# An encoder layer on eight cores: opening by single chunks, with modulation a chunk further ahead and GpSimd in the normalisation

**Trace summary.** The page is one execution under the profiler, slowest core; times in us unless marked ns, Lnnn a source line. Parts: engine busy times, 40 slices in busy tenths (PEclk is TensorE's granted clock), DMA queues, the critical chain, the costliest instruction groups (busy, mean ns, idle before and its releaser), DMA issues.

```text
span 571.5 us, 9446 instructions; the slowest of 8 cores (566.6 to 571.5 us)
## 1 busy us (share of the span) xinstructions
PE 543.7 (95%) x3774; PEld 478.9 (84%) x3774; DVE 400.2 (70%) x621; ACT 321.7 (56%) x426; POOL 30.0 (5%) x32
## 2 busy tenths in 40 slices
PE   4989999999999999999999999999989988999995
PEld 1368899888877898899999998888988768999995
DVE  3367766799776574587575854755779568999894
ACT  5633443343325652674736346865996268888871
POOL 0000000000000000001456300000000000000000
PEclk9989999999999999999999999999999999999998
DMA  8969896632340705515422129999699999999951
GB/s 239 341 232 246 241 289 190 182 91 67 111 146 2 235 25 154 167 49 164 142 75 75 73 75 271 334 321 328 240 314 282 334 326 329 334 341 318 341 192 38
DMA packets 21939, 117.90 MB, mean 206 GB/s; under 512 B 2168, under 2 KB 6664, under 8 KB 9096
## 3 DMA queue, kind: packets, MB, share of 16 engines
q1 hardware_dynamic: 21896, 117.30, 64.0%
HBM read 116.76 MB, written 0.53 MB: 205 GB/s over the span
## 4 chain that ended last, share of the span: by engine, by line
PE 67%; DVE 12%; ACT 9%; DMA 7%; issue 3%; SPq 1%; ACTq 0%; DVEq 0%
PE BANK L596 44%; DMA RAW<-in_stream 7%; PE PG L615 4%; DVE LO L543 2%; PE PG L772 2%; ACT HI L985 2%; PE PM L759 2%; PE PG L816 2%; DVE XB L1496 2%; PE PG L789 1%; PE BANK L670 1%; DVE PX L1408 1%; PE PG L837 1%; PE BANK L873 1%; PE PV L615 1%
## 5 line engine op out<-in xcount | busy, mean ns | idle before, releaser
L543 DVE TENSOR_TENSOR LO<-RAW,HI 128x2048 fp32r<-128x2048 f32 x72 | 162.1, 2259 | 32.7 <-ACT HI L985 31.2
L596 PE MATMUL BANK<-HI,HS 128*128 128x256 f32 x880 | 162.2, 286 | 2.2 <-DVE LO L543 1.8
L985 ACT ACTIVATE HI<-RAW 128x2048 fp32r<-128x2048 f32 x72 | 136.0, 1893 | 26.3 <-DMA RAW<-in_stream 13.8
L596 PEld LDWEIGHTS BANK<-HI,HS 128*128 128x128 f32 x880 | 137.0, 192 | 4.7 <-DVE LO L543 2.2
L596 PE MATMUL BANK<-LO,HS 128*128 128x256 f32 x440 | 124.4, 283 | 0.0
L596 PE MATMUL BANK<-HS,HI 128*128 128x512 f32 (+1 forms) x384 | 110.5, 366 | 0.0
L596 PEld LDWEIGHTS BANK<-LO,HS 128*128 128x128 f32 x440 | 84.3, 192 | 0.0
L596 PEld LDWEIGHTS BANK<-HS,HI 128*128 128x128 f32 x384 | 69.7, 188 | 10.3 <-issue 0.2
L596 PE MATMUL BANK<-HS,LO 128*128 128x512 f32 (+1 forms) x192 | 69.6, 362 | 0.0
L1339 DVE CUSTOM_DVE_ANT_0 RAW<-RAW,CB 128x1024 f32<-128x1024 f32 x36 | 44.1, 1224 | 26.3 <-DMA RAW<-in_stream 25.2
L596 PE MATMUL BANK<-HI,H2H 128*128 128x256 f32 x168 | 48.6, 290 | 0.4 <-DVE H2L L1612 0.4
(11 more groups left out here) (293 smaller groups left out, 826.6 us busy)
## 6 DMA issues: line engine op xcount, KB each, us to landing
RAW<-in_stream SPq DMA_DIRECT2D x100, 1024.0 KB, 10.8
XT<-in_xt SPq DMA_DIRECT2D x4, 1024.0 KB, 13.0
BIAS<-in_bias SPq DMA_DIRECT2D x8, 320.0 KB, 8.8
RAW<-in_stream SPq DMA_DIRECT2D x2, 512.0 KB, 5.6
G<-gate_rows SPq DMA_DIRECT2D x2, 512.0 KB, 11.8
CSTG<-in_cst SPq DMA_DIRECT2D x1, 640.0 KB, 6.0
CB<-in_c SPq DMA_DIRECT2D x1, 512.0 KB, 4.2
XO<-in_xo SPq DMA_DIRECT2D x1, 512.0 KB, 11.9
```

Of the source, the lines that this page charges most:

```text
L543: ins = engine.tensor_tensor(part(LO, k, *c), part(RAW, k, *c), high_cols(p, *c).bitcast(F32), ALU.subtract)
L596: last = pe.matmul(to, l, r, start=(begins and k == 0 and m == 0), stop=(ends and k == n - 1 and m == 2))
L985: F(high_cols(p, 0, width), part(RAW, k, 0, width), ACT.Copy).then_inc(hi_done, 1)
```

**Starting point.**

- time, median of 3 (lowest to highest): 573.89 us (573.49 to 574.19)
- the profiled execution's own time: 573.32 us
- span in the profile, slowest core (all: 566.6 to 571.5): 571.5 us
- busy: TensorE, VectorE, ScalarE, GpSimd: 95%, 70%, 56%, 5%
- chain that ended last: TensorE, VectorE, ScalarE, DMA: 67%, 12%, 9%, 7%
- first product of the first matrix; end of the opening: 35.6 us; about 70 us
- granted clock of TensorE, 35.6 to 41.0 us; 41 to 110 us: 0.68; 1.00
- DMA while the opening loads, 16 to 24 us: 352 GB/s

**Computes.**

```python
mod = silu(c) @ w_ada + b_ada
shift1, scale1, gate1, shift2, scale2, gate2 = split(mod, 6)
h = rmsnorm(x, norm1_w) * (1 + scale1) + shift1
p = h @ w_in        # then three token mixers, merge, projection, SwiGLU, final norm
rmsnorm = lambda x, w: x * rsqrt(mean(x * x) + 1e-6) * w
```

**Patch.** Modulation matrix 1 moves behind the first weight matrix. The broadcast of c is no longer loaded: TensorE makes it from eight products with an identity. Three buffers that serve later as HI hold modulation matrices 3 to 5 at first. VectorE adds squares in pairs, squares chunk 7 and keeps all 128 partitions' sums in one step. Chunks 0, 1, 2, 3, 5 and 7 take their modulation from TensorE one by one, 4 and 6 from VectorE. Normalisation is separated from scaling: GpSimd multiplies chunks 2 to 7 by the reciprocal root, VectorE chunks 0 and 1; ScalarE applies scale and shift, once for the high part and once in place in fp32, and VectorE subtracts. A chunk's three products are issued in three passes, with modulation work between them. A chain of small decay parameters moves behind the opening.

```diff
+OPEN_SLOTS = 3
+POOL_FROM = 2
+RAWS = RING + 10 + OPEN_SLOTS
...
-ADA_PE = (2, 3, 4, 5, 6, 7)
-ADA_PAIR = {2: 0, 4: 1, 6: 2}
...
-STREAM = [("ada", 0), ("ada", 1), ("w", 0)] + [("ada", e) for e in range(2, NADA1)] + [("w", 1)] + [("ada", e) for e in range(8, 11)]
+ADA_PE = (0, 1, 2, 3, 5, 7)
+STREAM = [("ada", 0), ("w", 0)] + [("ada", e) for e in range(1, 8)] + [("w", 1)] + [("ada", e) for e in range(8, 11)]
...
+OPENING = {("ada", 3 + n): RAWS - OPEN_SLOTS + n for n in range(OPEN_SLOTS)}
 for _e in STREAM:
...
+    if _e in OPENING:
+        SLOT[_e], BEFORE[_e], NTH_LOAD[_e] = OPENING[_e], None, 1
...
-            sp.dma_start(CB[:, :], cvec.to_broadcast([P, T])).then_inc(cb_ld, 16)
             sp.dma_start(PRM[:, :], prm).then_inc(prm_ld, 16)
             sp.dma_start(CK[:, :], cst[:, CC_KEEP:NCST]).then_inc(ck_ld, 16)
+            for j in range(4):
+                sp.dma_start(XT[:, 2 * j:2 * j + 2, :], xt[:, 2 * j:2 * j + 2, :]).then_inc(x_ld[j], 16)
...
+            pool.wait_ge(rstd1, 2)
+            for k in range(POOL_FROM, KD):
+                pool.tensor_tensor(XT[:, k, :], XT[:, k, :], RSTD[:, :], ALU.mult).then_inc(xs_pool, 1)
...
+            def modulation_sums(e):
+                i, r = ADA_PE.index(e), ("ada", e)
+                if i:
+                    pe.wait_ge(sum_read, i)
                 else:
-                    pe.wait_ge(rstd1, 1)
-                for j in range(4):
+                    pe.wait_ge(cb_ready, 1)
+                pe.wait_ge(raw_ld[SLOT[r]], 16 * NTH_LOAD[r])
+                for k in range(KD):
+                    g = slice(NLR * (k % 4), NLR * (k % 4) + NLR)
+                    last = pe.matmul(PM[g, HALF:HALF + 256], CSR[:, k, :], RAW[SLOT[r]][:, k * 256:(k + 1) * 256], start=(k < 4),
+                                     stop=(k >= 4))
+                last.then_inc(sum_done, 1)
+            def modulation_columns(e):
+                i = ADA_PE.index(e)
+                pe.wait_ge(sum_read, i + 1)
+                if i:
+                    pe.wait_ge(mod_read, i)
+                for j in range(2):
...
+                if part_of == "hi":
+                    pe.wait_ge(h_hi, k + 1)
+                    pe.wait_ge(first_hi, 1)
+                    if k >= 4:
+                        pe.wait_ge(hi_done, 1)
+                if part_of == "lo_w":
                     pe.wait_ge(first_lo, k // 4 + 1)
-                lo_w, s = part(LO, slot_of(0), k * 256, k * 256 + 256), slice(k * 256, k * 256 + 256)
-                hi_w = high_cols(0, s.start, s.stop)
-                pe.wait_ge(h_lo if lows else h_hi, k + 1)
+                if part_of == "lo_h":
+                    pe.wait_ge(h_lo, k + 1)
...
+            pe.wait_ge(c_ready, 1)
+            for k in range(KD):
+                last = pe.matmul(PM[:, k * P:(k + 1) * P], CSW[:, k, :], IDENT, start=True, stop=True)
+            last.then_inc(cb_sum, 1)
             pe.wait_ge(zero_ready, 1)
             for to in BANK + [PV]:
                 pe.matmul(to[:, :], ONES, ZERO[:, :], start=True, stop=False)
+            for j in range(4):
+                for h in range(2):
+                    if j == 3 or h == 0:
+                        pe.wait_ge(sq_pair, j + 1 + (h if j == 3 else 0))
+                    last = pe.matmul(PG[:, h * HALF:(h + 1) * HALF], ONES, SQ[2 * j][:, h * HALF:(h + 1) * HALF], start=(j == 0),
+                                     stop=(j == 3))
+                    if j == 3:
+                        last.then_inc(sq_used, 1)
+            modulation_sums(0)
+            modulation_columns(0)
+            for _ in range(3):
+                pe.matmul(BANK[0][:, 0:256], ONES, ZERO[:, 0:256], start=False, stop=False)
+            modulation_sums(1)
             for k in range(KD):
-                g = slice(NLR * (k % 4), NLR * (k % 4) + NLR)
-                pe.wait_ge(sq_ready, k + 1)
-                for h in range(2):
-                    last = pe.matmul(PG[g, h * HALF:(h + 1) * HALF], ONES[:, 0:NLR], SQ[k][:, h * HALF:(h + 1) * HALF],
-                                     start=(k < 4), stop=(k >= 4))
-                last.then_inc(sq_used, 1)
-            for h in range(2):
-                pe.wait_ge(sq_ready, KD + h + 1)
-                pe.matmul(PM[:, h * HALF:(h + 1) * HALF], ONES, RSTD[:, h * HALF:(h + 1) * HALF], start=True, stop=True
-                          ).then_inc(sq_used, 1)
-            pe.wait_ge(c_ready, 1)
-            idle_products(14)
-            for k in range(KD):
-                first_products(k, False)
-                if k + 2 in ADA_PAIR:
+                first_products(k, "hi")
+                if k + 1 in ADA_PE:
+                    modulation_columns(k + 1)
+                first_products(k, "lo_w")
+                if k + 2 in ADA_PE:
                     modulation_sums(k + 2)
-                first_products(k, True)
-                if k + 2 in ADA_PAIR:
-                    modulation_columns(k + 2)
-            pe.wait_ge(mod_read, len(ADA_PAIR))
+                first_products(k, "lo_h")
+            pe.wait_ge(mod_read, len(ADA_PE))
...
-            act.wait_ge(cb_ld, 16)
-            own(act, F(CSIG[:, :], CB[:, :], ACT.Sigmoid), csig)
...
+            for k in range(KD - 1):
                 if k % 2 == 0:
-                    act.wait_ge(x_bias_ld[k // 2], 16)
+                    act.wait_ge(x_ld[k // 2], 16)
                 F(SQ[k][:, :], XT[:, k, :], ACT.Square).then_inc(sq_ready, 1)
-            act.wait_ge(sq_used, KD)
             for h in range(2):
                 c = slice(h * HALF, (h + 1) * HALF)
-                F(RSTD[:, c], PG[:, c], ACT.Copy).then_inc(sq_ready, 1)
+                act.wait_ge(sq_used, h + 1)
+                step(F(RSTD[:, c], PG[:, c], ACT.Ln, bias=EP[:, 0:1], scale=1.0 / D))
             act.sem_inc(pg_free, 1)
             for h in range(2):
                 c = slice(h * HALF, (h + 1) * HALF)
-                act.wait_ge(sq_used, KD + h + 1)
-                step(F(RSTD[:, c], PM[:, c], ACT.Ln, bias=EP[:, 0:1], scale=1.0 / (NLR * D)))
-            act.sem_inc(rstd1, 1)
-            for h in range(2):
-                c = slice(h * HALF, (h + 1) * HALF)
                 F(RSTD[:, c], RSTD[:, c], ACT.Exp, scale=-0.5).then_inc(rstd1, 1)
-            def modulation_rows(n):
-                act.wait_ge(sum_done, 2 * ADA_PAIR[n] + 2)
-                if ADA_PAIR[n]:
-                    act.wait_ge(mod_done, ADA_PAIR[n])
-                F(ROWS_IN[:, :], PG[:, 0:HALF], ACT.Copy).then_inc(sum_read, 1)
+            def modulation_rows(e):
+                i = ADA_PE.index(e)
+                act.wait_ge(sum_done, i + 1)
+                act.wait_ge(mod_done, i)
+                F(ROWS_IN[:, 0:256], PM[:, HALF:HALF + 256], ACT.Copy).then_inc(sum_read, 1)
             for k in range(KD):
-                act.wait_ge(xs_ready, k + 1)
-                F(HS[:, k, :], XT[:, k, :], ACT.Identity, bias=MOD[:, k:k + 1]).then_inc(h_hi, 1)
-                if k + 1 in ADA_PAIR:
+                if k < POOL_FROM:
+                    act.wait_ge(xs_ready, k + 1)
+                else:
+                    act.wait_ge(xs_pool, k - POOL_FROM + 1)
+                act.wait_ge(scl_ready, k + 1)
+                shift, scale = MOD[:, k:k + 1], SCL[:, 0, k:k + 1]
+                own(act, F(HS[:, k, :], XT[:, k, :], ACT.Identity, bias=shift, scale=scale), h_hi)
+                if k + 1 in ADA_PE:
                     modulation_rows(k + 1)
-                if k == 5:
+                F(XT[:, k, :], XT[:, k, :], ACT.Identity, bias=shift, scale=scale).then_inc(h_full, 1)
+                if k == 0:
+                    act.wait_ge(raw_ld[slot_of(0)], 16 * NTH_LOAD[("w", 0)])
+                    F(high_cols(0, T, COLS), RAW[slot_of(0)][:, T:], ACT.Copy).then_inc(hi_done, 1)
+                if k == 6:
                     high_part(1)
...
+            def square_pair(j):
+                dve.wait_ge(sq_ready, 2 * j + 2)
+                own(dve, tt(SQ[2 * j][:, :], SQ[2 * j][:, :], SQ[2 * j + 1][:, :], ALU.add), sq_pair)
+            def modulation(e):
+                dve.wait_ge(mod_done, ADA_PE.index(e) + 1)
...
+                scale_of(e)
+            def normed(k):
+                own(dve, tt(XT[:, k, :], XT[:, k, :], RSTD[:, :], ALU.mult), xs_ready)
+            def low_chunk(k):
+                dve.wait_ge(h_hi, k + 1)
+                dve.wait_ge(h_full, k + 1)
+                tt(HS[:, KD + k, :], XT[:, k, :], HS[:, k, :].bitcast(F32), ALU.subtract).then_inc(h_lo, 1)
...
+            square_pair(0)
+            dve.wait_ge(cb_sum, 1)
+            own(dve, dve.tensor_copy(CB[:, :], PM[:, :]), cb_ready)
+            square_pair(1)
+            square_pair(2)
+            dve.wait_ge(x_ld[3], 16)
+            step(tt(SQ[7][:, :], XT[:, 7, :], XT[:, 7, :], ALU.mult))
+            dve.wait_ge(sq_ready, 7)
+            for h in range(2):
+                c = slice(h * HALF, (h + 1) * HALF)
```

(188 more changed lines are left out.)

21 lines of the change are left out of this document (7 added, 14 removed).

**After the run.** The edit cost 1.1% of the run time.

The changed kernel takes 579.36 us (578.99 to 582.8) against 574.04 us (573.49 to 574.63) for the kernel before: ratio 1.0106, 95% interval 1.0066 to 1.0146.

What follows compares the result with a forecast made beforehand. The opening was taken to end with TensorE's eighth chunk, its start bound by the norm, later stages by TensorE and loads. Gains 6.5 + 2.4 + 6.2 less 6 and 2 gave 7.1 us: 567.2 us, between 563.5 and 571.5.

Steps and rivals of the forecast that it cites:

- That the opening shifts the rest: Whole kernel: what the opening gives up arrives at the end; later stages, bound by TensorE and loads, shift with it, less a little.
- the reciprocal root is ready near 26.3 us: Opening: x whole near 19 us, VectorE's sums near 21.6, rsqrt near 26.3.
- the norm binds: Before the first product: weights land near 25.4 us, so the norm, with rsqrt near 26.3, sets the start.
- The first product near 29 us: Opening's start: after rsqrt near 26.3, one chunk of 1.2 us and ScalarE's 1.15 give the first product near 29.
- the 6.5 us counted on here: Opening's start: gain from the first product coming near 29 us instead of 35.61.
- GpSimd at 2.9 us: Opening's normalisation: 1,094 ns for 384 columns scaled to near 2.9 us for 1,024; six chunks from 26.3 end near 44.
- The other side: Opening: GpSimd and VectorE slow each other, or chunks cost 5.3 us and loads are delayed; 575 us; slower: 0.07.
- Two stops of TensorE, 6.2 us: Opening's loop, before chunks 4 and 6 (52.05 to 55.15 and at 61.1): working a chunk ahead hides most of 6.2 us.
- A charge of 6 us for the new hand-overs: Opening's loop: ScalarE's doubled writing (2.3 us), VectorE's two modulation matrices (6 us) and short hand-over waits cost 6 us.
- 2.4 us less of TensorE: Opening's loop: three rounds of sums and columns become about 5.5 us of smaller ones, 2.4 less.
- Two microseconds for the low clock: Opening: fourteen idle products become three, so TensorE's low clock (0.68 after the start) may last longer, costing 2 us.

**Why the prediction was wrong.**

The cause of the outcome is that GpSimd's six products of 128x1024 and VectorE's operations exclude each other. With them on GpSimd the kernel took 1.0106 of the time before; with the same six products on VectorE and nothing else changed, 0.9943 (570.09 against 573.59 us). Put alone into the kernel before, as work that nobody reads, they made it 1.0177 (583.07 us). With only three of them on GpSimd (chunks 5 to 7) it was 1.0060. Below, the opening's end is the moment at which ScalarE reads the first finished accumulator of the first matrix, as the median of the cores.

- **That the opening shifts the rest: right.** The opening's end moved by 6.4 us and the time by 5.3; with VectorE doing all the normalisation by 3.7 and 3.5 the other way.
- **That the reciprocal root is ready near 26.3 us: right; that the norm binds: nearly.** It was ready at 26.7 on the profiled core. With VectorE doing all the normalisation, what TensorE did last before its first product on the profiled core was the sums of modulation matrix 1 (29.14 us, 1.07), for which it had waited until the matrix landed.
- **The first product near 29 us, from VectorE at 1.2 us per chunk: this is the step that failed.** It priced VectorE at the rate it has alone and GpSimd at 2.9 us per chunk, and then asked only whether GpSimd would be in time. From 27.13 us, VectorE's half chunk took 2.80 us instead of 0.69, the half copy 2.72 instead of 0.69, a low part 3.28 instead of 1.23, a chunk 3.38 instead of 1.22 and two scales of one column 2.00 each instead of 0.16: 12.0 us more than alone. The first product came at 34.9 us, so of the 6.5 us counted on here 0.4 came (35.3 before). Without GpSimd it came at 30.0, a microsecond off the forecast.
- **GpSimd at 2.9 us: right in size (2.83 measured on average), by luck in part.** It was scaled from a mean of 1,094 ns for 384 columns, and the same products take 828 ns at least, so the mean seems to have held waits already. Undisturbed, the product of 1,024 took 2.34 us.
- **The other side was named, but weighed too lightly.** "GpSimd and VectorE slow each other" stood there, with 575 us, and slower had a chance of 0.07. The trace before bore a sign of it, shown below the list.
- **What this looks like.** An operation of VectorE with one input in PSUM (modulation from PM, 26.94 and 41.38 us) took 0.16 us while GpSimd worked, and the next, with both inputs in SBUF and one column, 2.00. So the price is a whole turn of the other engine per operation, not a share of bandwidth. The Trainium skill, in "SBUF — State Buffer", section "SBUF: two separate sides", says that the port pair which the two engines share is "an exclusive lock, not a bandwidth split", taken by GpSimd or by a VectorE operation with two SBUF inputs or in a 2-port mode, for the whole instruction. The trace agrees: 3.3 us per pair of operations against 1.2 alone, and the one-input copy was held too (2.72 instead of 0.69).
- **Two stops of TensorE, 6.2 us, of which most was to hide: a second step that failed, as they were not there.** The chain before leaves TensorE for VectorE and ScalarE at 52.05 and 61.1 us, but TensorE is busy for 4.00 of 4.00 us from 50 to 54 and from 58 to 62. From first product to opening's end it idled 0.4 us before. There was next to nothing to hide.
- **A charge of 6 us for the new hand-overs and 2.4 us less of TensorE: both too large.** With VectorE doing all the normalisation, TensorE idled 3.6 us in that stretch (3.2 more than before) and was busy for 30.9 us, 1.1 less than on the cores that ran at full clock before (32.0). All terms together forecast that the stretch would get 0.6 us shorter; it got 1.6 us longer (34.6 against 33.0). So the near hit of this kernel (570.09 us in the range of 563.5 to 571.5) owes something to errors that cancel: 6.2 us that didn't exist against a charge some 3 us too high. Its waits come from VectorE's two modulation matrices and from the hand-overs. With the matrices moved to TensorE, TensorE idled only 1.7 us but was busy for 33.3, and the ratio was 0.9932 instead of 0.9943, within the intervals: a ring between ScalarE and VectorE of 4.5 us for each chunk and TensorE's own 4.5 us then set the same pace.
- **Two microseconds for the low clock: too small where it fell, and little of it on the path.** In the changed kernel all eight cores show 0.50 to 0.61 from 32 to 40 us, half of 2.4 GHz or little more, behind a wait for VectorE (5.28 us ahead of the first product on the profiled core). For the same work TensorE was busy 35.1 us there and 30.9 with VectorE doing all the normalisation, where seven of eight cores stay at 1.00 (the eighth, at 0.69, ends its opening at 66.6 us against a median of 64.6). But the first chunk's last pass waited for VectorE until 44.9 us, 10.2 us later than with GpSimd idle, and the opening's end is 10.0 us later: nearly all of the difference had arisen by then. Behind it, four groups of TensorE's products on the path ran at a lower clock (1.24 us for six products against 0.72), together 1.5 us longer. Filling the wait with idle products, so that the clock was 0.89 to 1.00 from 32 to 40 us, brought no time back (581.53 us). Exactly how much of the 9.4 us between the two kernels (1.0106 less 0.9943, of 574) is clock was not separated.

The sign in the kernel before: its products of 384 columns on VectorE (after x14: least, median and greatest duration in ns, first and last start), and the two engines side by side:

```profile
L1496 DVE TENSOR_TENSOR XB<-XB,K x14: 546/820/1224, 279.6 to 325.1; 128x384 f32<-128x384 f32 x14
...
278.70 4.92 POOL L563 TENSOR_TENSOR XB<-PXO 128x384 f32<-128x384 f32 x4 [5.83 <-PE PG L784]
287.47 3.64 POOL L563 TENSOR_TENSOR XB<-PXO 128x384 f32<-128x384 f32 x4 [3.85 <-PE PG L789]
...
282.85 1.19 DVE L1496 TENSOR_TENSOR XB<-XB,K 128x384 f32<-128x384 f32 x1
286.16 0.55 DVE L1496 TENSOR_TENSOR XB<-XB,K 128x384 f32<-128x384 f32 x1
287.57 1.20 DVE L1496 TENSOR_TENSOR XB<-XB,K 128x384 f32<-128x384 f32 x1
```

One shape takes 0.55 us between two bursts of GpSimd (at 286.16) and 1.2 inside them: the same stop.

**What to carry to other kernels.**

Work given to GpSimd is not free for VectorE. Where both read SBUF, each VectorE operation with two SBUF inputs waited here for a whole GpSimd instruction, however small it was itself (2.00 us for one column), and a copy with one input did too; so count VectorE's operations in that stretch, not its busy time, and look in the trace for one shape with very different durations. And a chain of waits that leaves the main engine is no stop of it: before a stop is counted as a gain, look at the engine's busy time in that window (here 4.00 of 4.00 us). Where the main engine has no idle time in a stage, splitting the stage by chunks can only win by an earlier start or by less work, and its hand-overs can cost (3.6 us of idle time here instead of 0.4).

**What the runs showed of the hardware.**

A product of 128x1024 fp32 took GpSimd 2.34 us at best and up to 3.34 us next to VectorE, which needs 1.22 us for it alone. The two engines then take turns: 3.3 us a round, for a product of 1,024 columns as for the low part of the weights; a VectorE scale of a single column takes 2.00 us instead of 0.16. Six such products on GpSimd, whose results nobody used, cost a whole kernel 9.5 us (583.07 against 573.59). TensorE's clock stood at its lower level, or little above (0.50 to 0.61 from 32 to 40 us), behind the wait ahead of the first product, and filling this wait with idle products only moved the fall behind the next wait (0.89 from 32 to 40 us, then 0.50, on the profiled core).
